# One program block for keys, values and forgetting attention, with the newest keys' maxima of heads 1 to 7 taken inside attention

## The chip, the cores and the metric

The kernel runs on all 8 cores of one Trainium2 chip. Every core runs the same program on its own slice of the sequence and computes 256 of the 2048 output rows; the cores exchange nothing. The metric is the device time of the slowest core in microseconds (us), lower is better.

Each core has five engines with queues of their own: PE multiplies matrices, DVE is the vector engine, ACT the scalar engine, POOL the general engine, and SP here only issues DMA transfers. An instruction waits on semaphores that other engines or finished transfers count up; within an engine everything goes in program order.

## The reference

The layer is a normalised input projection, window attention beside "forgetting attention" (FoX), an output projection, and a gated MLP with a short convolution. The change sits at the seam between making the keys and values and FoX:

```
def fox_mixer(q, k, v, log_f):
    F = jnp.cumsum(log_f, axis=1)
    ...
        s = einsum(q, k) * (d ** -0.5)
        s = s + (F[query] - F[key])
        s = where(kpos <= qpos, s, -inf)
        p = softmax(s)
        return einsum(p, v)
```

There are 8 FoX heads of 64 features, 2048 keys and, on each core, 256 own queries plus 2 halo rows (Q = 258). The softmax needs a shift per query. The kernel takes it from rough scores: one pass of rounded queries against rounded keys, with the key's F added, and the maximum over all keys. The exact scores come later and subtract that shift.

## The kernel before, in words

The work of a core goes in three parts. First come its own projections. Then keys and values are made for all 2048 positions (up to 341 us): 8 blocks of 256 positions, each as 32 quarters of matmuls, with the window attention of 8 heads and the rough FoX scores woven in. Then comes attention with the output projection and the MLP (341 us to the end). The first two parts are one `nc.Block()` program and the third is another. A Block ends for every engine at a branch, and the next one starts when a barrier has released all five engines.

Inside the second part a table `STEPS` gives, for each quarter (0 to LAST - 1 = 255, and H + 1 = 9 steps more), the side work that PE issues after that quarter's matmuls; DVE walks the same table. "X" is one tile of rough scores: `fox_rough(h, t)` on PE (L1331, and L1334 adds the causal mask for t = 13 to 15), then `fox_maximum(h, t)` on DVE (L1161), which adds the key's forget sum `negF8` and takes the maximum into `fox_top[h]`. After a head's 16 tiles its 258 maxima go through a transposition ("FT", L1341 on PE, `fox_column` L1169 and L1170 on DVE) and back ("FC", L1349 on PE, `fox_row` L1180 on DVE) into the row of `q_h1` that the exact scores use. Side results share three PSUM banks in turn, so a side matmul waits until DVE has read the one three turns back (`side_read`). The X of the last block, two tiles for each of 8 heads, can only follow that block's keys:

```
for n, (h, t) in enumerate((h, t) for h in range(H) for t in range(b * TB, (b + 1) * TB)):
    at = (b + 1) * CHUNKS * QUARTERS + 1 + 2 * n if b + 1 < NB else LAST - H + 1 + n
    STEPS[at].append(("X", h, t))
for kind, after in (("FT", (4, 6)), ("FC", (7, 9))):
    for h in range(2):
        STEPS[LAST - H + 1 + after[h]].append((kind, h, 0))
```

The last keys go through four engines: DVE scales them out of PSUM (L1065), ACT rounds them (`keys_high`, L969), POOL takes the remainder (`keys_low`, L879), and SP stores both parts to the DRAM tensor `k_parts` (`store_k`, L762). Head 0's keys, values and queries for attention are loaded before the part ends; its newest 256 keys and values come by `first_head_rest` (L792, L795). SP's last lines in the part wait for all these transfers. DVE's last two instructions finish `negF` (L1214, L1216), the bias that ACT adds in attention.

In the third part, heads go one after another, 16 key tiles each. For tile u PE issues the exact score (L1848, L1849, and L1851 for the mask) into one of five banks, ACT takes the exponential (L1534), and 7 tiles later PE weighs the values (L1863). SP's queue sets the order of the loads, and each line is issued after the one before it:

```
load_keys(1)
load_values(1)
for e in range(2):
    for tile, kind in ((more_hl[0:HD], 2), (more_hl[HD:P], 3), (more_h1[0:HD], 2)):
        sp.dma_start(...)                      # queries of heads 2 to 7, L1494
for h in range(2, H):
    load_keys(h)                               # L1479, waits for the scores of head h - 2
    load_values(h)                             # L1487, after a unit of w_out; waits until head h - 2 is weighed
```

A head's keys are three transfers of 512 KB, its values one of 512 KB. `load_values(1)` also waits for two of POOL's memsets (`made`). Head h + 1's maxima are transposed at tile 0 of head h (`tops`, L1825) and turned back at tile 7 (`row`, L1831), for heads 2 to 7. DVE does the division of the finished head (L1641, L1645) after that row.

## Time and profile before

| what | value |
|---|---|
| time, median of 2 runs | 693.92 us (693.49 to 694.34) |
| profiled execution, its own time | 692.58 us |
| span of its slowest core (core 1) | 691.1 us |
| spans of all cores | 680.7 to 691.1 us |
| PE busy, core 1 | 627.2 us, 91% |
| DVE, ACT, POOL busy | 450.5, 309.4, 102.4 us |
| read from and written to HBM | 83.80 MB, 16.47 MB |

The span runs from the first to the last instruction of the core; the execution's own time is 1.5 us longer. Lines such as L1479 are lines of this kernel. Shares of busy time are averages over parts with different limits, so the seam has to be read by itself.

### The profile page before, as it was taken

To read this page: it belongs to the slowest core of one execution; us is meant where nothing else is said; L and a number is where in the kernel's file an instruction comes from. 1 tells how busy PE (TensorE), PEld (TensorE's weight loads), DVE (VectorE), ACT (ScalarE), POOL (GpSimd) and SP (SyncE) were. 2 spreads that over 40 slices of the span, in tenths; PEclk is the share of its full clock that TensorE was granted. 3 is DMA by queue.
4 is the path that set the end of the run, shared out by engine and by line. 5 is a ranking of instruction groups with operands and counts; after the bars stand their busy time and mean duration, and the time that the engine had idled before them with its cause. 6 is when DMAs were issued, how large, how long until landed. Compare 5 with 4: busy or idle time off the path is not lost.

```text
span 691.1 us, 15025 instructions; the slowest of 8 cores (680.7 to 691.1 us)
## 1 busy us (share of the span) xinstructions
PE 627.2 (91%) x4653; PEld 596.4 (86%) x4653; DVE 450.5 (65%) x809; ACT 309.4 (45%) x564; POOL 102.4 (15%) x150
## 2 busy tenths in 40 slices
PE   3998898999998999999797999996999999999982
PEld 2888788999898899889686989996999999999981
DVE  3597447786668687665811224667697777777765
ACT  5564223334152432312254666555465555555552
POOL 1063422232222232224200000000000000000000
PEclk9999799999899999999789999998999999999997
DMA  8795794334142412117399999662256666666601
GB/s 230 245 291 129 141 181 154 125 92 127 48 131 75 142 52 77 48 48 155 91 210 214 202 217 228 198 196 83 61 161 179 186 183 186 187 181 185 175 1 62
DMA packets 58365, 101.51 MB, mean 147 GB/s; under 512 B 21328, under 2 KB 40976, under 8 KB 55920
## 3 DMA queue, kind: packets, MB, share of 16 engines
q1 hardware_dynamic: 58288, 100.55, 54.5%
q8 instruction: 41, 0.67, 0.4%
q14 instruction: 36, 0.29, 0.2%
HBM read 83.80 MB, written 16.47 MB: 145 GB/s over the span
## 4 chain that ended last, share of the span: by engine, by line
PE 40%; DVE 3%; DMA 2%; issue 2%; SPq 2%; ACT 1%; POOL 0%; DVEq 0%; ACTq 0%; POOLq 0%
PE all_banks L141 10%; PE all_banks L142 9%; PE all_banks L143 9%; PE all_banks L1863 7%; DMA all_parts<-k_parts 2%; PE all_banks L1848 2%; PE all_banks L1849 2%; SPq L1494 1%; DVE last_conv L1771 0%; DVE last_conv L1769 0%; DVE all_parts L1691 0%; PE all_banks L1851 0%; DVE last_mix L1813 0%; POOL all_parts L1519 0%; DVE last_mix L1724 0%
## 5 line engine op out<-in xcount | busy, mean ns | idle before, releaser
L1235 PE MATMUL all_banks<-all_parts,window_x_parts 128*128 128x260 f32 x768 | 110.6, 294 | 4.1 <-ACT all_raw L978 4.1
L141 PE MATMUL all_banks<-last_h_hi,all_parts 128*128 128x258 f32 x352 | 101.1, 287 | 7.4 <-DVE last_h_lo L1734 5.9
L1235 PEld LDWEIGHTS all_banks<-all_parts,window_x_parts 128*128 128x128 f32 x768 | 103.3, 199 | 4.5 <-issue 4.5
L142 PE MATMUL all_banks<-last_h_lo,all_parts 128*128 128x258 f32 x352 | 99.7, 283 | 0.0
L143 PE MATMUL all_banks<-last_h_hi,all_parts 128*128 128x258 f32 x352 | 99.5, 283 | 0.0
L1691 DVE TENSOR_TENSOR all_parts<-all_raw,all_parts 128x1024 fp32r<-128x1024 f32 x69 | 84.1, 1218 | 6.2 <-ACT all_parts L1546 5.9
L1863 PE MATMUL all_banks<-last_scratch,all_parts 128*128 128x258 f32 x256 | 79.3, 396 | 0.0
L1534 ACT ACTIVATE last_scratch<-all_banks,attention_negF 128x258 f32<-128x258 f32 x128 | 60.1, 477 | 40.3 <-PE all_banks L1849 32.2
L141 PE MATMUL all_banks<-window_x_parts,all_parts 128*128 128x256 f32 x256 | 74.6, 291 | 0.0
L1161 DVE SCALAR_TENSOR_TENSOR attention_fox_top<-all_banks,kv_negF,attention_fox_top 128x258 f32<-128x258 f32 x120 | 57.0, 481 | 26.5 <-PE all_banks L1331 21.4
L141 PEld LDWEIGHTS all_banks<-last_h_hi,all_parts 128*128 128x128 f32 x352 | 67.0, 190 | 8.2 <-issue 8.1
L1546 ACT ACTIVATE all_parts<-all_raw 128x1024 fp32r<-128x1024 f32 x69 | 72.2, 1047 | 0.0
L143 PE MATMUL all_banks<-window_x_parts,all_parts 128*128 128x256 f32 x256 | 72.1, 281 | 0.0
L142 PE MATMUL all_banks<-window_x_parts,all_parts 128*128 128x256 f32 x256 | 72.0, 281 | 0.0
L142 PEld LDWEIGHTS all_banks<-last_h_lo,all_parts 128*128 128x128 f32 x352 | 67.4, 192 | 0.0
L143 PEld LDWEIGHTS all_banks<-last_h_hi,all_parts 128*128 128x128 f32 x352 | 67.2, 191 | 0.0
L141 PE MATMUL all_banks<-last_m_hi,all_parts 128*128 128x256 f32 x176 | 49.4, 281 | 2.6 <-DVE last_m_lo L1782 2.6
L1331 PE MATMUL all_banks<-kv_fox_q,kv_k_hi 128*128 128x258 f32 x128 | 40.1, 316 | 11.8 <-DVE kv_scores_sb L1103 5.4
L142 PE MATMUL all_banks<-last_m_lo,all_parts 128*128 128x256 f32 x176 | 49.8, 283 | 0.0
L143 PE MATMUL all_banks<-last_m_hi,all_parts 128*128 128x256 f32 x176 | 49.7, 282 | 0.0
L1848 PE MATMUL all_banks<-last_q_hl,all_parts 128*128 128x258 f32 x96 | 46.0, 479 | 4.0 <-DMA all_parts<-k_parts 4.0
L141 PEld LDWEIGHTS all_banks<-window_x_parts,all_parts 128*128 128x128 f32 x256 | 48.3, 189 | 0.5 <-issue 0.2
(262 smaller groups left out, 1404.3 us busy)
## 6 DMA issues: line engine op xcount, KB each, us to landing
all_raw<-w_a SPq DMA_DIRECT2D x22, 512.0 KB, 3.9
all_raw<-w_g SPq DMA_DIRECT2D x22, 512.0 KB, 3.9
all_raw<-w_down SPq DMA_DIRECT2D x22, 512.0 KB, 3.8
all_parts<-k_parts SPq DMA_DIRECT2D x21, 512.0 KB, 8.3
all_raw<-w_own SPq DMA_DIRECT2D x10, 512.0 KB, 8.6
v_all<-all_raw SPq DMA_DIRECT2D x16, 260.0 KB, 2.3
window_x_block<-xT SPq DMA_DIRECT2D x4, 1024.0 KB, 6.4
all_raw<-xT SPq DMA_DIRECT2D x4, 1024.0 KB, 8.3
```

The lines of the kernel that those rows point to most:

```text
L141: nc.tensor.matmul(out, w_hi, x_hi, start=start, stop=False)
L142: nc.tensor.matmul(out, w_hi, x_lo, start=False, stop=False)
L143: return nc.tensor.matmul(out, w_lo, x_hi, start=False, stop=stop)
L1161: nc.vector.scalar_tensor_tensor(out, ps_s[:, turn % BANKS, 0:Q], negF8[:, t, h:h + 1], out, ALU.add, ALU.max).then_inc(side_read, 1)
L1235: i = nc.tensor.matmul(ps_v[:, e, 0:VH], x[:, b % 2, k, t * P:(t + 1) * P], w[:, k, e * VH:(e + 1) * VH], start=first, stop=last)
L1331: i = nc.tensor.matmul(out, k_hi[:, b % 2, h // 2, t % TB * P:(t % TB + 1) * P], fox_q[:, h], start=True, stop=not masked)
L1534: nc.scalar.activation(prob[:, u % RING], ps_s[:, u % SCORES, 0:Q], ACT.Exp, scale=SCALE, bias=negF[:, t, h:h + 1]).then_inc(exp_done, 1)
L1546: nc.scalar.activation(w_hi[n % PARTS], raw[:, n % RAWS], ACT.Copy).then_inc(w_hi_done, 1)
L1691: nc.vector.tensor_tensor(w_lo[n % PARTS], raw[:, n % RAWS], w_hi[n % PARTS].bitcast(F32), ALU.subtract).then_inc(w_lo_done, 1)
L1848: nc.tensor.matmul(out, k_hh[h % 2][:, keys], q_hl(h), start=True, stop=False)
L1849: i = nc.tensor.matmul(out, k_l1[h % 2][0:HD + 1, keys], q_h1(h), start=False, stop=not masked)
L1863: nc.tensor.matmul(out, value[h % 2][:, t].bitcast(F32), prob[:, u % RING], start=t == 0, stop=t == NT - 1).then_inc(weighted, 1)
```

## The change

The third part no longer opens a Block. Its five programs are returned as functions, and each engine calls its own at the end of its program in the second part; explicit waits stand where the barrier stood. The table keeps the last block's X for head 0 alone, and "FT" and "FC" for head 0. The 14 other X (heads 1 to 7, tiles 14 and 15) become `late_rough` on PE and `late_maximum` on DVE, at tiles 3 and 5 of the head before; they use PSUM bank 7, which the transpositions use too. Head h + 1's `tops` moves from tile 0 to tile 8 and its `row` from tile 7 to tile 11, and head 1 is now among them. The split of the window heads' output (L1651, L1653) moves behind head 1's row on DVE. Head 0's newest keys and values get semaphores of their own, for which PE waits at tile 14.

The diff without lines that only change their indentation, cut to its core:

```
-def own_and_keys_and_values(nc, c, dram, R1, win, fox):
+def own_and_keys_and_values(nc, c, dram, R1, win, fox, last):
...
-            STEPS[at].append(("X", h, t))
-    for kind, after in (("FT", (4, 6)), ("FC", (7, 9))):
-        for h in range(2):
-            STEPS[LAST - H + 1 + after[h]].append((kind, h, 0))
+            if b + 1 < NB or h == 0:
+                STEPS[at].append(("X", h, t))
+    STEPS[LAST - H + 5].append(("FT", 0, 0))
+    STEPS[LAST - H + 7].append(("FC", 0, 0))
...
                 for i in range(2):
                     sp.wait_ge(k_out[i], 32 * NB)
                     sp.wait_ge(v_out[i], 16 * NB)
...
+                sp.wait_ge(k_done, NB * 2)
+                sp.wait_ge(weighted, H)
+                sp.wait_ge(biased, H)
+                sp.wait_ge(k_lo_done, NB * 2)
+                sp.wait_ge(lo_done, NB * KD)
+                last["sync"](sp)
...
+                pool.wait_ge(k_done, NB * 2)
+                pool.wait_ge(weighted, H)
+                pool.wait_ge(k_lo_done, NB * 2)
+                pool.wait_ge(sums_done, NT)
+                last["gpsimd"](pool)
...
+                act.wait_ge(sums_done, NT + 2)
+                last["scalar"](act)
...
+                last["vector"](dve)
...
+                pe.wait_ge(side_read, len(TURN))
+                pe.wait_ge(o_done, H)
+                last["tensor"](pe)
...
-        with nc.Block() as block:
-            @block.sync
-            def _(sp):
+        def sync(sp):
...
+            def late_maximum(h, e):
+                dve.wait_ge(late_scored, 2 * (h - 1) + e + 1)
+                if e:
+                    dve.wait_ge(late_read, 2 * (h - 1) + 1)
+                top = c["fox_top"][:, h]
+                nc.vector.scalar_tensor_tensor(top, ps_t[:, 0:Q], fox["negF8"][:, BLOCK_T0 + e, h:h + 1], top,
+                                               ALU.add, ALU.max).then_inc(late_read, 1)
...
-            split_output(0, 2)
-            split_output(2, 2)
             for h in range(H):
-                if 2 <= h + 1 < H:
+                if h + 1 < H:
+                    late_maximum(h + 1, 0)
+                    late_maximum(h + 1, 1)
                     column(h + 1)
                     row(h + 1)
+                if h == 0:
+                    split_output(0, 2)
+                    split_output(2, 2)
...
+            def late_rough(h, e):
+                if e:
+                    pe.wait_ge(late_read, 2 * (h - 1) + 1)
+                elif h > 1:
+                    pe.wait_ge(row_done, h - 1)
...
+                out = ps_t[:, 0:Q]
+                nc.tensor.matmul(out, fox["k_hi"][:, h // 2, e * P:(e + 1) * P], fox["queries"][:, h], start=True, stop=False)
+                nc.tensor.matmul(out, c["eye"][:], c["causal"][:, BLOCK_T0 + e - NT + WT], start=False, stop=True).then_inc(late_scored, 1)
...
             def tops(h):
-                if h > 2:
-                    pe.wait_ge(row_done, h - 2)
+                pe.wait_ge(late_read, 2 * h)
...
+                if u == 0:
+                    pe.wait_ge(fox["keys_in"], 16 * 3)
+                    pe.wait_ge(fox["q_in"], 16 * 6)
+                    pe.wait_ge(fox["ones_done"], 2)
+                if u == 3:
+                    pe.wait_ge(fox["k_copied"], NB * 2)
+                if u == BLOCK_T0:
+                    pe.wait_ge(fox["late_keys_in"], 16 * 3)
...
-                    if 2 <= h + 1 < H:
-                        if t == 0:
+                    if h + 1 < H:
+                        if t in (3, 5):
+                            late_rough(h + 1, (t - 3) // 2)
+                        if t == 8:
                             tops(h + 1)
-                        if t == 7:
+                        if t == 11:
                             row(h + 1)
```

How the order moves is seen at three places. On PE before, the end of the keys and values is a run of X pairs (the last of the eleven that follow the last keys stands here), then the Block's end, the barrier, and head 0's first score:

```order
L1331 MATMUL all_banks<-kv_fox_q,kv_k_hi 128x258 [waits kv_fox_q_in,kv_k_hi_done,kv_side_read,first_causal_ready]
L1334 MATMUL all_banks<-attention_causal,all_eye 128x258
L737 UNCONDITIONAL_BRANCH
L1819 UNCONDITIONAL_BRANCH [waits barrier_Pool_Activation_PE_DVE_SP_release]
L1848 MATMUL all_banks<-all_parts 128x258
L1849 MATMUL all_banks<-all_parts 128x258
```

On PE after the change, head 0's X and "FC" follow the last keys, and the first score follows them directly. In this kernel L1349 and L1352 are the X, L1367 and L1368 the "FC", L1896 and L1897 the score:

```order
L1349 MATMUL all_banks<-kv_fox_q,kv_k_hi 128x258 [waits kv_fox_q_in,kv_k_hi_done,kv_side_read,first_causal_ready]
L1352 MATMUL all_banks<-attention_causal,all_eye 128x258
L1367 MATMUL all_banks<-all_ident,kv_col 1x128 [waits kv_side_read]
L1367 MATMUL all_banks<-all_ident,kv_col 1x128
L1368 MATMUL all_banks<-all_ident,kv_col_halo 1x2
L1896 MATMUL all_banks<-all_parts 128x258 [waits kv_side_read,kv_o_done,all_fox_keys_in,all_fox_q_in,kv_ones_done]
L1897 MATMUL all_banks<-all_parts 128x258
```

Ten X pairs, those of head 3, tile 14, to head 7, tile 15, are gone from between, with head 1's transpositions; the other four, of heads 1 and 2, are gone from among the last keys' matmuls ahead of this piece. The barrier has become a wait of the first score on `kv_side_read`, `kv_o_done` and the transfers for head 0.

On SP before, the last store of keys is followed by the Block's waits, the barrier, and head 1's loads:

```order
L762 DMA k_parts<-kv_k_hi 128x2x256 [waits kv_k_lo_done]
L762 DMA k_parts<-kv_k_lo 128x2x256
L737 UNCONDITIONAL_BRANCH [waits kv_k_out0,kv_v_out0,kv_k_out1,kv_v_out1,all_fox_keys_in,all_fox_values_in,all_fox_q_in]
L1472 UNCONDITIONAL_BRANCH [waits barrier_Pool_Activation_PE_DVE_SP_release]
L1479 DMA all_parts<-k_parts 64x2048 x3
L1487 DMA all_parts<-v_all 128x16x64 [waits last_made]
```

On SP after the change, head 1's keys wait for the stores and the second part's engines by name:

```order
L765 DMA k_parts<-kv_k_hi 128x2x256 [waits kv_k_lo_done]
L765 DMA k_parts<-kv_k_lo 128x2x256
L1499 DMA all_parts<-k_parts 64x2048 [waits kv_k_out0,kv_v_out0,kv_k_out1,kv_v_out1,all_fox_late_keys_in,all_fox_late_values_in,all_fox_values_in,all_fox_q_in,kv_k_done,kv_weighted,kv_biased,kv_k_lo_done,first_x_lo_done]
L1499 DMA all_parts<-k_parts 64x2048 x2
L1507 DMA all_parts<-v_all 128x16x64 [waits last_made]
L1514 DMA last_q_hl<-q_parts 64x3x258 x2
```

The two branches are gone, and no wait of SP is on DVE's or PE's last instruction any more (`kv_k_done` is PE's last key matmul).

On PE inside attention, before, a score pair (L1848, L1849) is followed by the weighing (L1863) alone at most tiles. After the change, tile 3 of head 1 reads as follows, with the late rough score of head 2 as L1858 and L1859 and the weighing as L1915; tile 5 is alike but for the wait, which is on DVE's reading of the first:

```order
L1896 MATMUL all_banks<-all_parts 128x258 [waits last_exp_done]
L1897 MATMUL all_banks<-all_parts 128x258
L1858 MATMUL all_banks<-kv_fox_q,kv_k_hi 128x258 [waits last_row_done]
L1859 MATMUL all_banks<-attention_causal,all_eye 128x258
L1915 MATMUL all_banks<-last_scratch,all_parts 128x258 [waits last_exp_done]
```

Two more matmuls now stand between the score and the weighing at each of these tiles, in heads 0 to 6.

## Rows read from the trace of the kernel before

**Rows 1.** Stages of core 1: from:to, length, busy by engine (count), clock, DMA share, GB/s

```profile
331.00:341.30 10.30, 6.64 (x33) 4.57 (x32) 8.04 (x20) 0.63 (x1) 1.26 (x1) 0.79 0.17 56
...
343.20:370.20 27.00, 22.95 (x119) 20.08 (x118) 5.26 (x10) 14.74 (x33) 1.45 (x3) 0.86 1.03 210
376.00:450.00 74.00, 74.00 (x453) 66.86 (x452) 31.69 (x51) 44.46 (x93) 0.00 (x0) 1.00 0.91 212
```

**Rows 2.** Timeline, all engines, 329 to 345 us: start, duration, engine, line, [idle before <-releaser]

```profile
329.04 0.41 PE L1341 MATMUL all_banks<-all_ident,attention_fox_top 128*128 128x128 f32 x2 [0.39 <-DVE attention_fox_top L1161]
...
331.40 0.69 DVE L1065 TENSOR_TENSOR all_raw<-all_banks,kv_inv_bc 128x512 f32<-128x512 f32 x1 [0.22 <-PE all_banks L143]
...
333.13 1.26 POOL L879 TENSOR_TENSOR kv_k_lo<-all_raw,kv_k_hi 128x512 fp32r<-128x512 f32 x1 [8.06 <-ACT kv_k_hi L969]
...
334.87 0.47 SPq L762 DMA_DIRECT2D k_parts<-kv_k_lo  x1
...
340.72 0.29 DVE L1216 TENSOR_TENSOR attention_negF<-attention_negF,all_core 128x128 f32<-128x128 f32 x1
...
341.30 1.73 SPq L1479 DMA_DIRECT2D all_parts<-k_parts  x3
...
341.34 0.55 PE L1848 MATMUL all_banks<-all_parts 128*128 128x258 f32 x1 [1.59 <-PEq L737]
...
343.49 1.94 ACT L1534 ACTIVATE last_scratch<-all_banks,attention_negF 128x258 f32<-128x258 f32 x5
...
344.36 0.37 SPq L1487 DMA_DIRECT2D all_parts<-v_all  x1
```

**Rows 3.** DMA issues, 334.8 to 335.5 us: count, KB each, us to landing

```profile
k_parts<-kv_k_lo SPq DMA_DIRECT2D x1, 256.0 KB, 2.5
```

**Rows 4.** The chain that ended last, in order of time, 355 to 371 us

```profile
356.63 13.60 DMA all_parts<-k_parts
```

**Rows 5.** Timeline of PE, two masked X pairs in a row

```profile
325.90 0.28 PE L1331 MATMUL all_banks<-kv_fox_q,kv_k_hi 128*128 128x258 f32 x1
...
326.13 0.29 PE L1331 MATMUL all_banks<-kv_fox_q,kv_k_hi 128*128 128x258 f32 x1
```

**Rows 6.** Timeline of PE, 365 to 384 us: the seam of heads 1 and 2

```profile
370.47 0.36 PE L1848 MATMUL all_banks<-last_q_hl,all_parts 128*128 128x258 f32 x1 [4.03 <-DMA all_parts<-k_parts]
...
370.78 0.39 PE L1825 MATMUL all_banks<-all_ident,attention_fox_top 128*128 128x128 f32 x2
...
371.54 0.78 PE L1848 MATMUL all_banks<-last_q_hl,all_parts 128*128 128x258 f32 x1
...
372.82 0.78 PE L1848 MATMUL all_banks<-last_q_hl,all_parts 128*128 128x258 f32 x1
...
376.39 0.47 PE L1848 MATMUL all_banks<-last_q_hl,all_parts 128*128 128x258 f32 x1
...
377.07 0.47 PE L1848 MATMUL all_banks<-last_q_hl,all_parts 128*128 128x258 f32 x1
```

**Rows 7.** Timeline of PE, 384 to 409 us: tile 0 of heads 3 and 4

```profile
384.44 0.39 PE L1825 MATMUL all_banks<-all_ident,attention_fox_top 128*128 128x128 f32 x2
396.52 0.38 PE L1825 MATMUL all_banks<-all_ident,attention_fox_top 128*128 128x128 f32 x2
```

**Rows 8.** Timeline of PE on core 5: tile 0 of heads 2 and 3

```profile
368.49 0.63 PE L1825 MATMUL all_banks<-all_ident,attention_fox_top 128*128 128x128 f32 x2
...
382.92 0.38 PE L1825 MATMUL all_banks<-all_ident,attention_fox_top 128*128 128x128 f32 x2
```

**Rows 9.** PE alone, core 1: from:to, length, busy (count), clock, DMA share, GB/s

```profile
75.00:84.00 9.00, 8.94 (x41) 0.50 0.52 101
```

**Rows 10.** Timeline of DVE, 396 to 412 us: a finished head's division and split

```profile
403.02 1.79 DVE L1641 RECIPROCAL last_rec<-all_banks 64x129 f32<-64x129 f32 x2
404.92 0.42 DVE L1645 TENSOR_TENSOR all_oT<-all_banks,last_rec 64x258 f32<-64x258 f32 x1
...
405.84 0.43 DVE L1653 TENSOR_TENSOR last_o_lo<-all_oT,last_o_hi 128x258 fp32r<-128x258 f32 x1
```

More of the change, by code:

```diff
@@ L717, in own_and_keys_and_values @@
         weighted, rec_done, o_done = m.sem("weighted"), m.sem("rec_done"), m.sem("o_done")
+        fox |= {"queries": fox_q, "k_hi": k_hi[:, (NB - 1) % 2], "negF8": negF8, "k_hi_done": k_hi_done, "k_copied": k_copied,
+                "ones_done": ones_done}
         head_kv = lambda h: h // (H // KVH)
@@ L791, in first_head_rest @@
                                        (fox["k_l1"][0][0:HD, last], k_lo[0:HD, 0, 0])):
-                        sp.dma_start(tile.bitcast(F32), part.bitcast(F32)).then_inc(fox["keys_in"], 16)
+                        sp.dma_start(tile.bitcast(F32), part.bitcast(F32)).then_inc(fox["late_keys_in"], 16)
                     sp.wait_ge(v_copied, NT)
                     for t in range(TB):
-                        sp.dma_start(fox["value"][0][:, BLOCK_T0 + t, 0:HD].bitcast(F32), v_st[:, t, 0:HD]).then_inc(fox["values_in"], 16)
+                        sp.dma_start(fox["value"][0][:, BLOCK_T0 + t, 0:HD].bitcast(F32), v_st[:, t, 0:HD]).then_inc(fox["late_values_in"], 16)
                 queries_stored(sp)
@@ L828, in _ @@
                     sp.wait_ge(v_out[i], 16 * NB)
-                sp.wait_ge(fox["keys_in"], 16 * 6)
-                sp.wait_ge(fox["values_in"], 16 * (1 + TB))
+                sp.wait_ge(fox["late_keys_in"], 16 * 3)
+                sp.wait_ge(fox["late_values_in"], 16 * TB)
+                sp.wait_ge(fox["values_in"], 16)
                 sp.wait_ge(fox["q_in"], 16 * 6)
+                sp.wait_ge(k_done, NB * 2)
[4 more added lines that the diff above has]
+                last["sync"](sp)
             @block.gpsimd
@@ L1440, in forgetting_attention_and_mlp @@
         placed, made = m.sem("placed"), m.sem("made")
+        late_scored, late_read = m.sem("late_scored"), m.sem("late_read")
         k_in = [m.sem(f"k_in{i}") for i in range(2)]
@@ new lines, in sync, with load_keys, load_values @@
+        def sync(sp):
+            def load_keys(h):
+                if h >= 2:
+                    sp.wait_ge(scored, (h - 1) * NT)
+                for tile, part in ((k_hh[h % 2][0:HD], 0), (k_hh[h % 2][HD:P], 0), (k_l1[h % 2][0:HD], 1)):
+                    sp.dma_start(tile.bitcast(F32), dram["k_parts"][part, h // 2, half_of(h)]).then_inc(k_in[h % 2], 16)
+            def load_values(h):
+                if h >= 2:
+                    sp.wait_ge(weighted, (h - 1) * NT)
+                else:
+                    sp.wait_ge(made, 2)
+                sp.dma_start(value[h % 2][:, :, 0:HD].bitcast(F32),
+                             dram["v_all"].rearrange("t p n -> p t n")[:, :, h * HD:(h + 1) * HD]).then_inc(v_in[h % 2], 16)
+            load_keys(1)
+            load_values(1)
+            for e in range(2):
+                for tile, kind in ((more_hl[0:HD], 2), (more_hl[HD:P], 3), (more_h1[0:HD], 2)):
+                    sp.dma_start(tile.rearrange("p (j e) q -> p e j q", e=2)[:, e].bitcast(F32),
+                                 dram["q_parts"][kind, e * HD:(e + 1) * HD, 1:]).then_inc(placed, 16)
+            for h in range(2, H):
+                load_keys(h)
+                for n in range((h - 2) * RAWS // (H - 2), (h - 1) * RAWS // (H - 2)):
+                    sp.dma_start(raw[:, n], dram["w_out"][n]).then_inc(w_in[n], 16)
+                load_values(h)
+            sp.wait_ge(placed, 16 * 6)
+            sp.dma_start(x1[:], dram["x_own"][:, :, QW:WIN]).then_inc(x_in, 16)
+            sp.dma_start(tap_sb[:], dram["taps"]).then_inc(taps_in, 16)
+            for n, (kind, j) in enumerate(STREAM):
+                if n < RAWS:
+                    continue
+                sp.wait_ge(w_lo_done, n - RAWS + 1)
+                source = {"out": dram["w_out"], "a": dram["w_a"], "g": dram["w_g"], "down": dram["w_down"]}[kind][j]
+                sp.dma_start(raw[:, n % RAWS], source).then_inc(w_in[n % RAWS], 16)
+            for i in range(4):
+                sp.wait_ge(y_added, i + 1)
+                sp.dma_start(dram["out"][:, 2 * i:2 * i + 2], x1[:, 2 * i:2 * i + 2, HALO:]).then_inc(stored, 16)
+            sp.wait_ge(stored, 64)
@@ L1974, in build_program @@
+    return {"sync": sync, "gpsimd": gpsimd, "scalar": scalar, "vector": vector, "tensor": tensor}
 def build_program(shapes):
@@ L2004, in build_program @@
                   "after": a.sb("after", [P, NT, H]), "total": a.sb("total", [P, NT, H]), "negF": a.sb("negF", [P, NT, H]), "F_ref8": a.sb("F_ref8", [P, H])}
+            last = forgetting_attention_and_mlp(nc, c, dram, R1, fox)
             with ExitStack() as window:
@@ L2013, in build_program @@
                                 c["raw"][:, BLOCK_AT:BLOCK_AT + KD * BLK].rearrange("p (k n) -> p k n", k=KD)]
-                own_and_keys_and_values(nc, c, dram, R1, win, fox)
-            forgetting_attention_and_mlp(nc, c, dram, R1, fox)
+                own_and_keys_and_values(nc, c, dram, R1, win, fox, last)
     return nc
```

814 lines of the change are left out of this document (391 added, 423 removed).

## The prediction

> **What bounds the kernel now.** I read four views in this order: the table of stages, the timeline of all engines at the seam, the DMA issues, and the chain that ended last.
>
> The stages show that the seam is loose and attention is tight. From 331.00 to 341.30 us PE is busy for 6.64 of 10.30 us and the DMA engines for 0.17 of the time; from 376 to 450 us PE is busy for all of 74.00 us [rows 1]. So time taken off PE inside attention's later heads counts in full, and so does time added to it. Between lies a third regime: from 343.20 to 370.20 us the DMA share is 1.03, that is, the 16 engines have no room left [rows 1]. The chain that ended last follows the DMA there and not PE: the last of head 2's three key transfers, issued at 356.63, is under way for 13.60 us [rows 4], and PE waits 4.03 us for it before head 2's first score at 370.47 [rows 6]. All that PE does in heads 0 and 1 is therefore covered: whatever it gains there, it waits longer at 370.
>
> What starts this chain is SP's first load of head 1's keys at 341.30 [rows 2]. From that to the landing at 370.23 (356.63 and 13.60) are 28.9 us of transfers that follow one another: head 1's keys and values, the queries of six heads, head 2's keys. SP could not issue earlier because the Block ended with its slowest engine, DVE, whose last instruction starts at 340.72 and takes 0.29. The keys themselves had been ready long before: the last store begins to issue at 334.87 [rows 2] and lands 2.5 us later, at 337.4 [rows 3].
>
> **The change part by part.** The sum is made for core 1 of the profiled execution (692.58 us, span 691.1), which lies 1.34 us under the median of 693.92; I carry the difference over to the median.
>
> *The start of the loads.* SP now waits for the stores and no longer for DVE's last instruction. In the old order the stores land at 337.4. They also come earlier, since eight of the removed matmuls stood among the last keys' matmuls. Two masked X pairs start 0.23 us apart [rows 5], so four pairs are 0.9 us. The FT of head 0 idled 0.39 us for a DVE maximum [rows 2]; in the new order the maxima of heads 1 and 2 no longer stand before the one it waits for, so I take this off too. From there the chain is as it was: DVE copy at 331.40, POOL remainder at 333.13, store [rows 2]; none of these was held up by anything but its predecessor. So head 1's keys are issued at 337.4 - 0.9 - 0.4 = 336.1 instead of 341.3, which is 5.2 us earlier. The bounds: 3.9 if the chain does not move up, and 6.5 if SP's wait for POOL's memsets (head 1's values were issued only at 344.36, about 1.3 us after the keys' issues ended at 343.03) also cost the stream something. I take 5.2, because the DMA engines had the three key transfers to do meanwhile.
>
> *What the earlier first score brings.* DVE still has its copy of the last keys, one maximum, head 0's row and `negF`, so I estimate PE's first score at 332 instead of 341.34 [rows 2]. Head 0 and head 1 then end near 359: two heads of 12.08 us (below), 0.9 for their four late pairs, and about 2 us until ACT's first exponential, which before starts 2.15 us after the first score (343.49 and 341.34) [rows 2]. Head 2's keys land at 370.2 - 5.2 = 365.0. So the nine us saved here become a wait of about 6 us, and are worth nothing beyond the 5.2. For the same reason the four late pairs of heads 1 and 2, head 1's transpositions in head 0, DVE's later split of the window heads, and POOL's memsets beside it cost nothing. Without that cover the pairs would be 4 x 0.23 = 0.9 us and the transpositions twice about 0.4 [rows 6].
>
> *The moved rough scores.* The pairs of heads 3 to 7 run in heads 2 to 6, where PE has no gap [rows 1]. Ten pairs of 0.23 to 0.24 us are +2.4 us. They were free before only in the sense that the seam's 10.30 us was PE's wait for DVE. The lower bound is half of that, should a pair hide behind the weight loads between score and weighing; the upper bound is in a rival below. DVE's two maxima per head run beside PE, as does the move of `tops` and `row` by eight and four tiles: the row is due only at the next head's tile 0.
>
> *The clock after the wait.* The granted clock falls when PE waits. After the 4.03 us wait head 2's tiles start 1.28 us apart (371.54, 372.82), where they later take 0.68 (376.39, 377.07) [rows 6]; from tile 0 of head 2 to tile 0 of head 3 are 13.66 us (370.78 to 384.44), where an undisturbed head takes 12.08 (384.44 to 396.52) [rows 6, 7]. So the slower level, 1.2 GHz, costs 1.6 us here. Core 5 lost 14.43 - 12.08 = 2.35 us (368.49 to 382.92) [rows 8]. The longest slow stretch behind a wait is 75 to 84 us: nine us at clock 0.50 with PE busy throughout [rows 9]. At the paces above, 1.28 against 0.68, nine slow us would lose 4.2 us. With a wait of 6 instead of 4 us I take core 5's price, +0.8 over core 1's; the bounds are 0 and +2.7.
>
> The Trainium skill, "TensorE: Matmul & The Clock Gate", section "HAM oscillation — how this bites in real kernels", has a rule that speaks against this change: a matmul kernel whose waits for DMA are long is throttled in the wait and begins the next piece cold. By that rule alone a wait that only moves and grows gains nothing at its end and is paid again in clock; rows 6 agree that it is paid once already.
>
> *Sum.* -5.2 + 2.4 + 0.8 = -2.0 us. From 692.58 that gives 690.6; from the median, 693.9 - 2.0 = **691.9 us**. With the bounds together the case runs from -6.5 + 1.2 + 0 = -5.3 to -3.9 + 2.4 + 2.7 = +1.2, that is 688.6 to 695.1.
>
> **The rivals.**
>
> *The loads are hidden after all.* If the 28.9 us shrink, since PE and the loads now overlap differently, head 2 begins when PE gets there: about 359 instead of 370.47, and with no slow tiles. That is -11.5 - 1.6 + 2.4 = -10.7, or 683.2. For it speaks SP's idle gap before 344.36 [rows 2]; against it the DMA share of 1.03 over 27 us with 210 GB/s moved [rows 1]. Bytes and engines stay the same.
>
> *The shared bank becomes a wait.* This one ends slower. `late_rough` for tile 15, and then `tops`, wait on DVE's reading of bank 7. DVE now reaches a head's maxima only after the division and split that begin behind the former head's row: from 403.02 to the split's end at 406.27, 3.3 us [rows 10]. From tile 11 to tile 3 of the next head are eight tiles of 0.68, 5.4 us, so there should be 2 us to spare. If DVE is later than that, PE stands still in five heads, and none of it is covered. It decides from 0.4 us a head on (2.0 over five heads); with 1 us a head the sum is +3.0, or 696.9.
>
> *The change does not do what it says.* If the loads start no earlier, since a store's landing or another of SP's new waits comes as late as DVE did, only the moved matmuls are left: +2.4, or 696.3. The landing at 337.4 [rows 3] speaks against it.
>
> **How the numbers follow.** The forecast has 0.72, the hidden loads 0.10, the shared bank 0.12, no earlier loads 0.06. The forecast's own range is 688.6 to 695.1. For 8 times in 10 I go a little beyond it to both sides, 687.0 to 695.5: that takes in the weaker forms of the three rivals and leaves out their full prices. 2% of 693.9 is 13.9 us, about what a measurement of this kernel can tell from no change. No case reaches that, so within 2% has 0.96, and 0.02 go to either side for sums of several mishaps or gains.
>
> **What would show it.** In the changed kernel's profile SP should issue head 1's keys near 336, and PE start its first score near 332. PE should wait for head 2's keys for 5 to 7 us and start head 2 near 365. A head from 3 to 5 should take about 12.5 instead of 12.08 us, with no wait of PE on DVE between heads 2 and 7. The prediction is wrong if head 2 starts before 362 (the DMA was no bound), after 368 (the loads did not move), or if the heads grow by clearly more or less than 0.5 us.

## The result and the profile after

The changed kernel takes 688.47 us (median of 11 runs, 685.81 to 690.65), the kernel before, run beside it on the same chip, 693.51 us (10 runs). The ratio is 0.9928 with a 95% interval of 0.9910 to 0.9945, that is 5.0 us less (3.8 to 6.2). This is under 2%, and inside the range given for 8 times in 10 (687.0 to 695.5 us), but two and a half times the predicted gain of 2.0 us and close to the lower bound of the forecast's sum (-5.3). Some executions of either kernel have a die at a lower granted clock and take several per cent longer; all ratios here leave them out.

The profiled execution takes 688.34 us, and its slowest core is core 2 (span 686.8 us; the eight spans run from 677.7 to 686.8, before from 680.7 to 691.1). The timeline of core 2 at the seam, all engines, as in [rows 2]; columns as there:

```profile
327.02 0.28 PE L143 MATMUL all_banks<-window_x_parts,all_parts 128*128 128x256 f32 x1
...
327.48 0.69 DVE L1082 TENSOR_TENSOR all_raw<-all_banks,kv_inv_bc 128x512 f32<-128x512 f32 x1 [0.75 <-PE all_banks L143]
...
328.83 0.48 DVE L1197 TENSOR_SCALAR all_parts<-all_banks,attention_F_ref 1x258 fp32r<-1x258 f32 x1 [0.18 <-DVE attention_F_ref L1194]
329.20 1.28 POOL L889 TENSOR_TENSOR kv_k_lo<-all_raw,kv_k_hi 128x512 fp32r<-128x512 f32 x1 [6.42 <-ACT kv_k_hi L984]
329.33 1.29 DVE L1231 TENSOR_TENSOR attention_negF<-attention_negF,attention_after 128x128 f32<-128x128 f32 x1
...
329.87 0.36 PE L1896 MATMUL all_banks<-all_parts 128*128 128x258 f32 x1 [2.03 <-DVE all_parts L1197]
...
330.73 0.29 DVE L1233 TENSOR_TENSOR attention_negF<-attention_negF,all_core 128x128 f32<-128x128 f32 x1
...
330.96 0.47 SPq L765 DMA_DIRECT2D k_parts<-kv_k_lo  x1
...
334.96 2.34 SPq L1499 DMA_DIRECT2D all_parts<-k_parts  x3
...
337.41 0.53 SPq L1507 DMA_DIRECT2D all_parts<-v_all  x1
```

The last matmul of the keys is the one at 327.02. PE's first score now follows it by under 3 us (329.87); before, it came at 341.34 [rows 2]. SP issues head 1's keys at 334.96 instead of 341.30, while PE is deep in head 0. (These are different cores: the last key matmul ended at 327.3 here and at 331.2 in [rows 2], so 3.9 of these 6.3 us are not the loads' own.) SP no longer waits for DVE but for the last store, issued at 330.96. The DMA issues of that stretch give its landing (count, KB, us from issue to landing), to set beside [rows 3]:

```profile
k_parts<-kv_k_lo SPq DMA_DIRECT2D x1, 256.0 KB, 3.4
```

So the store lands at 334.4, and SP is there half a us later. The chain that ended last, in order of time, as in [rows 4]:

```profile
337.98 7.25 SPq L1514
...
348.60 0.56 SPq L1499
349.20 0.60 SPq L1499
349.84 14.10 DMA all_parts<-k_parts
```

It is the same chain as before: SP issues the queries, then head 2's keys, and the last of these is under way for 14.10 us (13.60 before). PE meets it twice. The timeline of PE where head 1 begins, and then where head 2 begins, as in [rows 6, 7]:

```profile
346.10 0.55 PE L1896 MATMUL all_banks<-all_parts 128*128 128x258 f32 x1 [4.90 <-DMA all_parts<-k_parts]
...
347.16 0.78 PE L1896 MATMUL all_banks<-all_parts 128*128 128x258 f32 x1
...
348.45 0.78 PE L1896 MATMUL all_banks<-all_parts 128*128 128x258 f32 x1
```

```profile
364.18 0.36 PE L1896 MATMUL all_banks<-last_q_hl,all_parts 128*128 128x258 f32 x1 [2.93 <-DMA all_parts<-k_parts]
...
365.94 0.78 PE L1896 MATMUL all_banks<-last_q_hl,all_parts 128*128 128x258 f32 x1
...
367.23 0.78 PE L1896 MATMUL all_banks<-last_q_hl,all_parts 128*128 128x258 f32 x1
...
369.30 0.48 PE L1896 MATMUL all_banks<-last_q_hl,all_parts 128*128 128x258 f32 x1
...
372.01 0.39 PE L1864 MATMUL all_banks<-all_ident,attention_fox_top 128*128 128x128 f32 x2
...
384.56 0.38 PE L1864 MATMUL all_banks<-all_ident,attention_fox_top 128*128 128x128 f32 x2
```

The single wait of [rows 6] has become two: 4.90 us before head 1's first score and 2.93 us before head 2's. After each the tiles start 1.29 us apart (347.16 and 348.45; 365.94 and 367.23), as they did after the one wait before (1.28). The transpositions of two following heads are 12.55 us apart (372.01 and 384.56); before it was 12.08 [rows 7]. All that PE waits for from 325 to 460 us on core 2 (us in total, times, longest):

```profile
PE all_banks L1896 <- DMA all_parts<-k_parts: 7.8, 2, 4.9
PE all_banks L1896 <- DVE all_parts L1197: 2.0, 1, 2.0
```

The stages of core 2, columns as in [rows 1]:

```profile
331.00:334.00 3.00, 3.00 (x15) 2.86 (x14) 0.99 (x3) 2.58 (x7) 2.64 (x4) 0.50 0.54 177
...
346.00:350.40 4.40, 4.30 (x14) 3.78 (x15) 0.00 (x0) 1.43 (x3) 0.00 (x0) 0.50 1.07 197
```

```profile
337.00:364.20 27.20, 19.37 (x104) 16.58 (x101) 6.91 (x13) 10.11 (x22) 0.00 (x0) 0.87 1.03 205
364.20:376.00 11.80, 11.80 (x63) 10.43 (x63) 2.58 (x6) 5.84 (x13) 0.00 (x0) 0.86 1.01 218
376.00:436.00 60.00, 60.00 (x369) 54.29 (x368) 25.14 (x47) 37.20 (x79) 0.00 (x0) 1.00 0.94 209
```

The stream from 337 to 364 us is as full as before (DMA share 1.03, 205 GB/s, before 1.03 and 210). PE is busy all the time from 376 to 436 us. The clock's lower level (0.50) appears at 331 to 334 and at 346 to 350, that is in heads 0 and 1, behind which PE waits for the stream anyway, and once more, for a few tiles, after 364.18.

### The profile page after: what moved, and what is told of

It is laid out like the page before. It is cut to its first block, busy times and chain, and to the rows that moved or that the text cites. A ratio compares the mean times of both kernels' runs of the same rounds, so it can differ in the third digit from the quotient of the medians.

```text
span 686.8 us, 14971 instructions; the slowest of 8 cores (677.7 to 686.8 us)
## 1 busy us (share of the span) xinstructions
PE 622.8 (91%) x4653; PEld 592.9 (86%) x4653; DVE 450.9 (66%) x809; ACT 308.8 (45%) x563; POOL 102.2 (15%) x150
## 4 chain that ended last, share of the span: by engine, by line
PE 74%; DVE 7%; issue 5%; DMA 5%; ACT 3%; SPq 3%; POOL 1%; DVEq 1%; ACTq 0%; POOLq 0%
PE all_banks L141 14%; PE all_banks L142 13%; PE all_banks L143 13%; PE all_banks L1253 11%; PE all_banks L1915 7%; PE all_banks L1349 2%; DMA all_parts<-k_parts 2%; PE all_banks L1896 2%; PE all_banks L1897 2%; SPq L1514 2%; DMA attention_fox_top<-x_own 1%; DMA window_x_block<-xT 1%; PE all_banks L1333 1%; PE all_banks L572 1%; DVE kv_rec_and_sink L1160 1%
## 5 line engine op out<-in xcount | busy, mean ns | idle before, releaser
L1253 PE MATMUL all_banks<-all_parts,window_x_parts 128*128 128x260 f32 x768 | 107.1, 288 | 4.1 <-ACT all_raw L993 4.1
L1253 PEld LDWEIGHTS all_banks<-all_parts,window_x_parts 128*128 128x128 f32 x768 | 99.8, 193 | 4.5 <-issue 4.5
L1915 PE MATMUL all_banks<-last_scratch,all_parts 128*128 128x258 f32 x256 | 78.9, 395 | 0.0
L1178 DVE SCALAR_TENSOR_TENSOR attention_fox_top<-all_banks,kv_negF,attention_fox_top 128x258 f32<-128x258 f32 x106 | 50.6, 481 | 23.5 <-PE all_banks L1349 19.3
L141 PEld LDWEIGHTS all_banks<-window_x_parts,all_parts 128*128 128x128 f32 x256 | 48.3, 189 | 1.9 <-issue 1.7
L1896 PE MATMUL all_banks<-last_q_hl,all_parts 128*128 128x258 f32 x96 | 46.0, 479 | 2.9 <-DMA all_parts<-k_parts 2.9
L142 PEld LDWEIGHTS all_banks<-window_x_parts,all_parts 128*128 128x128 f32 x256 | 48.3, 189 | 0.2
```

Source lines behind the costliest of these rows:

```text
L141: nc.tensor.matmul(out, w_hi, x_hi, start=start, stop=False)
L142: nc.tensor.matmul(out, w_hi, x_lo, start=False, stop=False)
L1178: nc.vector.scalar_tensor_tensor(out, ps_s[:, turn % BANKS, 0:Q], negF8[:, t, h:h + 1], out, ALU.add, ALU.max).then_inc(side_read, 1)
L1253: i = nc.tensor.matmul(ps_v[:, e, 0:VH], x[:, b % 2, k, t * P:(t + 1) * P], w[:, k, e * VH:(e + 1) * VH], start=first, stop=last)
L1896: nc.tensor.matmul(out, k_hh[h % 2][:, keys], q_hl(h), start=True, stop=False)
L1915: nc.tensor.matmul(out, value[h % 2][:, t].bitcast(F32), prob[:, u % RING], start=t == 0, stop=t == NT - 1).then_inc(weighted, 1)
```

## Where the time went: eight cores side by side

One core of one execution says little, since the last key matmul itself varies by a few us from core to core. So each kernel's profiled execution is cut, on every core, at four points read from the timelines: the end of the last key matmul; SP's first issue of head 1's keys; PE's first score of head 2; the end of attention's matmuls. Means over the eight cores, in us (the first column counts from the span's start, the second and third from the last key matmul):

| kernel | last key matmul | SP issues head 1's keys | PE's first score | head 2's first score | from there to the end of attention | rest | mean span |
|---|---|---|---|---|---|---|---|
| before | 329.5 | +10.0 | +10.1 | +37.7 | 76.05 | 244.0 | 687.2 |
| changed | 327.2 | +7.7 | +2.6 | +34.7 | 77.62 | 243.5 | 683.0 |
| e1 | 328.2 | +7.5 | +11.5 | +34.9 | 75.67 | 243.5 | 682.3 |
| e2 | 327.4 | +7.3 | +7.7 | +34.5 | 77.91 | 244.2 | 684.0 |
| e3 | 327.1 | +9.7 | +2.6 | +36.1 | 77.60 | 243.4 | 684.2 |
| e12 | 327.4 | +14.3 | +2.6 | +40.3 | 77.11 | 244.2 | 689.0 |
| e4 | 328.4 | +7.4 | +2.6 | +34.3 | 75.67 | 243.5 | 681.9 |
| e6 | 326.2 | +0.7 | +2.6 | +29.4 | 78.02 | 244.1 | 677.8 |
| e7 | 329.5 | +0.3 | +11.5 | +33.8 | 75.32 | 244.0 | 682.6 |
| e9 | 327.2 | +1.0 | +2.6 | +27.4 | 79.19 | 243.8 | 677.6 |

From before to changed: -2.2 at the last key matmul, -2.4 until the loads start, -0.7 until head 2, +1.6 from there to the end of attention, -0.5 in the rest: -4.2 us of mean span, within the timed interval.

## The experiments

The theory (L): the time follows SP's first load of head 1's keys; the change helps because it frees SP from DVE's late end. The main rival (P): the gain is PE's earlier first score. A second one (M): the merged Block is the whole gain. The runs fell on several chips with different absolute times, so only ratios to the kernel before, run beside each on the same chip, are compared. Diffs are against the changed kernel.

**e1 and e11: one Block, with the maxima where they were.** 

```diff
-            if b + 1 < NB or h == 0:
-                STEPS[at].append(("X", h, t))
-    STEPS[LAST - H + 5].append(("FT", 0, 0))
-    STEPS[LAST - H + 7].append(("FC", 0, 0))
+            STEPS[at].append(("X", h, t))
+    for kind, after in (("FT", (4, 6)), ("FC", (7, 9))):
+        for h in range(2):
+            STEPS[LAST - H + 1 + after[h]].append((kind, h, 0))
...
-                if h + 1 < H:
-                    late_maximum(h + 1, 0)
-                    late_maximum(h + 1, 1)
...
```

> One block of programs as in the changed kernel, but all of the last block's rough scores stay where they were, behind the last keys, and the transpositions at tiles 0 and 7. Theory L (the time follows the start of SP's loads for head 1): SP no longer waits for DVE, so the loads start when the stores have landed, some 2.4 us earlier than before against the last key matmul (7.7 us after it instead of 10.1), while heads keep 12.07 us: about 691 us, 2.4 us faster than before. Rival P (the time follows PE's first score): PE still waits for DVE's last maxima, its first score comes about 1 us earlier: about 692.5 us. Rival M (the merged block is the whole gain): 688.5 us, like the changed kernel.

Measured: ratio 0.9940 (0.9923 to 0.9957). On core 1 the timeline of SP shows the last store and, 3.9 us behind it, the loads:

```profile
332.51 0.47 SPq L765 DMA_DIRECT2D k_parts<-kv_k_lo  x1
336.42 2.65 SPq L1499 DMA_DIRECT2D all_parts<-k_parts  x3
```

PE's first score is even later than before (+11.5), and yet most of the gain is there. Dropping the barrier alone lets SP go when its stores have landed, and heads 0 and 1 stay covered. The gain, 4.2 us (3.0 to 5.3), is above the 2.4 that L expected; in this pair of traces the last key matmul came 1.2 us earlier, though the work ahead of it is as before. By the time alone M would fit as well; e2 and e8 decide on it.

> The merged block with the maxima left in place, once more, beside the others. Theory L2: attention ends 110.5 us after the last key matmul here and 112.4 in the changed kernel, whose last key matmul comes 1.3 us earlier, so the two are within 1 us of each other, 0.993 to 0.994 of the kernel before. Rival (moving the maxima brings its own gain): 2 us or more slower than the changed kernel's 0.993, at 0.996 or above.

Measured: 0.9952 (0.9934 to 0.9971), the same as e1 within the intervals, and too wide to choose between the expectation (up to 0.994) and its rival (0.996).

**e2 and e8: the maxima moved, but two Blocks with the barrier between.**

```diff
-                last["sync"](sp)
-                last["sync"](sp)
...
+        with nc.Block() as block:
+            @block.sync
+            def _(sp):
+                last["sync"](sp)
```

(and so for each of the five engines)

> The newest keys' maxima of heads 1 to 7 inside attention as in the changed kernel, but attention is again a Block of its own behind a barrier. Theory L: the barrier opens when the last store has landed, so SP's loads start within 0.5 us of the changed kernel's, although PE's first score comes about 5 us later (behind the landing instead of behind DVE's last row); heads 0 and 1 are covered by the loads: about 689 us, 0 to 0.7 us slower than the changed kernel. Rival P: 5 us slower than the changed kernel, about 693.5 us. Rival M: the gain is gone, 693.5 us.

Measured: 0.9963 (0.9943 to 0.9982). So a gain is left, 2.6 us, where M expected none; against the changed kernel's 0.9928, which was not measured beside it, 2.4 us are missing (0.6 to 4.2), where L expected at most 0.7. On core 1, SP's loads and PE's first score:

```profile
333.08 1.73 SPq L1515 DMA_DIRECT2D all_parts<-k_parts  x3
```

```profile
333.48 0.55 PE L1912 MATMUL all_banks<-all_parts 128*128 128x258 f32 x1 [6.83 <-PEq L740]
```

PE waits 6.83 us at the end of its Block, and by the table that costs nothing: head 2 starts as in the changed kernel. Run again beside a repetition of the changed kernel:

> The changed kernel unaltered, as the anchor for its companions in this call: 0.993 of the kernel before, about 5 us faster.

Measured: 0.9928 (0.9905 to 0.9950).

> The moved maxima with attention as a Block of its own, once more, beside the changed kernel on the same chip. Against the last key matmul the traces have both at the same attention end (112.4 and 112.3 us), so theory L2 expects 0 to 1 us slower than the changed kernel; rival M (the missing barrier is worth more than the traces show): over 2 us slower.

Measured: 0.9923 (0.9898 to 0.9947). Side by side on one chip nothing is missing. The two runs of each kernel together leave 1.4 us for the missing barrier once the maxima are moved, with an interval that just includes nothing. M is refuted: each of the two parts alone brings most of the gain (3 to 4 us for e1 and e11, 2.6 and 5.3 for e2 and e8), and they don't add. Rival P is refuted from both sides: a score 5 us later (e2, e8) and one 9 us later (e1, e11) keep the gain, or nearly.

**e3 and e12: the changed kernel with the loads held back.** SP waits until PE has scored 12, or all 16, tiles of head 0.

```diff
+            sp.wait_ge(scored, 12)
             load_keys(1)
```

> The changed kernel, but SP holds head 1's loads until 12 of head 0's tiles are scored, some 5 us later than now; PE's programs are untouched. Theory L: all of it comes back at head 2's first score, about 5 us slower than the changed kernel, 693 to 694 us; less by what the waits of 1 to 3 us before head 2 leave uncovered is not to be expected, since they are waits for the same loads. Rival P: under 1 us slower.

Measured: 0.9997 (0.9975 to 1.0020); the whole gain is gone. The loads came only 2.0 us later in the mean (+9.7 for +7.7, where 5 us were expected), since PE is quick with 12 tiles, and the end of attention 1.35 us later. They start about where they start before (+10.0), and with that the earlier first score, the earlier last key matmul and the moved pairs together gain nothing in the times. The times lost more (about 4.8 us, interval about 2) than the one trace shows. The second run was made to settle the size:

> The changed kernel, with SP issuing head 1's keys only when PE has scored all 16 tiles of head 0 (e3 waited for 12, which put the keys' issue 9.7 us after the last key matmul in the mean of the cores, against 7.7 in the changed kernel). At the pace of e3 that is about 12.1 us after the last key matmul, 4.4 later than in the changed kernel and 2.1 later than in the kernel before. Theory L (the time follows the start of the loads): head 2's first score and the end of attention come 3 to 4.4 us later after the last key matmul than in the changed kernel (112.3 to 115.3 or more), and the ratio to the kernel before is 0.997 to 1.003. If the loads' start mattered only up to the point that e3 reached, the end of attention stays at e3's 113.7 and the ratio near 0.995. Rival P (PE's earlier first score is the gain): the ratio stays at 0.993 and the end of attention at 112.3.

Measured: 1.0019 (0.9983 to 1.0054). The loads came 6.7 us later than in the changed kernel (+14.3), more than expected, and the end of attention 5.1 us later; the ratios are 6.3 us apart. Here trace and time agree: of each us that the loads lose, about three quarters reach the end. This is L by itself, with neither Block nor maxima touched. What PE waits for on core 1:

```profile
PE all_banks L1897 <- DMA all_parts<-k_parts: 10.7, 2, 9.8
PE all_banks L1897 <- DVE all_parts L1197: 2.0, 1, 2.0
```

and the clock (columns as in [rows 1]):

```profile
350.00:355.00 5.00, 4.81 (x20) 4.33 (x21) 0.29 (x1) 1.91 (x4) 0.00 (x0) 0.63 1.19 214
365.00:378.00 13.00, 12.53 (x78) 11.31 (x78) 4.61 (x10) 7.15 (x15) 0.00 (x0) 1.00 1.09 243
```

The wait of 9.8 us before head 1 is followed by slow tiles (clock 0.63 in the first 5 us), but they lie in head 1, under the stream; head 2 runs at 1.00. From head 2's start to the end of attention it takes 77.11 us in the mean, less than any other kernel that has all the moved pairs. So the long wait costs no clock that counts.

**e4: the price of the moved pairs.** The rough scores of the newest 256 keys of heads 3 to 7 are left out (a constant tile stands in for them in the shift), so PE has no late pairs in heads 2 to 6.

```diff
...
-                        if t in (3, 5):
+                        if t in (3, 5) and h < 2:
                             late_rough(h + 1, (t - 3) // 2)
```

> The changed kernel without the ten late rough scores of heads 3 to 7 on PE: for these heads the shift takes the newest 256 keys' rough scores as zero (mask and forget sum are kept), so DVE's instructions stay and PE's twenty matmuls go. Theory L with the price of 0.46 us a head as the profile after has it (12.52 against 12.06 us): 2.3 us faster than the changed kernel, about 686.2 us. Rival: the pairs are hidden by the loads or given back by longer waits before head 2: no difference.

Measured: 0.9925 (0.9897 to 0.9953). The trace shows the price: from head 2's start to the end 75.67 instead of 77.62 us, and from the last key matmul to the end of attention 109.9 instead of 112.3, -2.4. Expected were 2.3 us. The times can't tell this from the changed kernel's 0.9928; the last key matmul came 1.2 us later in this execution, and the interval is 4 us wide.

**e6: the loads earlier still.** Heads 0 to 3 need only the first half of the stored keys, not the last store. So head 1's keys can go right behind the last key matmul, ahead of the last store, and head 4's keys wait for that store.

```diff
+                sp.wait_ge(k_done, NB * 2)
+                sp.wait_ge(k_out[0], 32 * NB)
+                last["keys"](sp)
...
+                if h == 4:
+                    sp.wait_ge(*fox["k_stored"])
...
-            load_keys(1)
```

> The changed kernel, but head 1's three key transfers are issued as soon as the last key matmul is done, ahead of the last store, since heads 0 to 3 do not need that store; the wait for it stands before head 4's keys. Theory L2 (loads and PE's heads 0 and 1 race to head 2's first score; in the changed kernel the loads lose): the loads start about 7 us earlier, the waits before heads 1 and 2 all but go, and head 2 starts some 30.5 us after the last key matmul, where PE now arrives, instead of 34.7: about 4 us faster than the changed kernel. Rival (the 1 to 3 us before head 2 are all there is to gain): at most 2 us faster.

Measured: 0.9886 (0.9859 to 0.9913), the lowest of all, 2.9 us under the changed kernel on the same chip (e5: 0.9928; about 4 us were expected), though the ends of the two intervals still overlap. In the trace the loads start 6.9 us earlier than in the changed kernel and head 2 starts 5.3 us earlier, three quarters again; the end of attention comes 4.9 us earlier. SP on core 1 (keys, last store, values, head 2's keys):

```profile
324.21 1.72 SPq L1497 DMA_DIRECT2D all_parts<-k_parts  x3
327.33 0.37 SPq L765 DMA_DIRECT2D k_parts<-kv_k_hi  x1
327.74 0.47 SPq L765 DMA_DIRECT2D k_parts<-kv_k_lo  x1
330.39 0.36 SPq L1515 DMA_DIRECT2D all_parts<-v_all  x1
...
338.61 1.78 SPq L1507 DMA_DIRECT2D all_parts<-k_parts  x3
```

**e7: the same early keys with the maxima where they were** (e1 and e6 together).

> The merged block without moved maxima, with the same earlier loads of head 1's keys. Theory L2: here PE's first score comes 11.5 us after the last key matmul, so PE arrives at head 2 some 34 us after it whatever the loads do, and only its waits of 0.7 to 1.9 us go: 0 to 1 us faster than the merged block alone, and 3 to 4 us slower than the changed kernel with early loads. Rival L (loads alone decide): as fast as that one or faster, since its heads are 0.46 us shorter.

Measured: 0.9905 (0.9884 to 0.9925). On core 1 the last thing PE waits for before head 2 is no DMA any more, but DVE at its first score:

```profile
341.69 0.55 PE L1900 MATMUL all_banks<-all_parts 128*128 128x258 f32 x1 [1.26 <-DVE attention_fox_top L1180]
```

None of the eight cores has a DMA wait there. Head 2 starts 33.8 us after the last key matmul, where e6 starts it after 29.4: with the loads out of the way, PE's late first score (+11.5) is the bound, and only now does moving the maxima pay on PE, too. But by the end of attention e7 has made up 2.7 us of this, mostly since its heads are shorter without the late pairs (75.32 instead of 78.02 us). In time the two are not apart (0.9905 and 0.9886), where 3 to 4 us were expected.

**e9 and e10: fewer queries ahead of head 2's keys.** SP issues the queries of six heads between head 1's values and head 2's keys, 10.6 us of the chain (337.98 to 348.60 above). Here only those of the next two heads go ahead, the rest behind head 2's keys; e9 does it on e6, e10 on the changed kernel. In both the loads of `w_out` move one head later as well.

```diff
...
+            queries(slice(0, 1), placed)
             for h in range(2, H):
                 load_keys(h)
...
+                if h == 2:
+                    queries(slice(1, 3), more_placed)
```

> The kernel with early keys of head 1, and fewer bytes ahead of head 2's keys: only the queries of heads 2 and 3 are loaded there (0.39 of 1.16 MB), those of heads 4 to 7 follow head 2's values, and the units of w_out move one head later. Theory L2: 0.77 MB at about 200 GB/s are 4 us, more than the waits of 1.4 to 4.5 us that were left before head 2; they go, and with them the slow first tiles of head 2 on the slow cores (up to 6 us): 3 to 4 us faster than with early keys alone, about 0.983 to 0.984 of the kernel before. Rival (what is taken from head 2's wait returns before heads 3 to 5, since the transfers run without a gap): no faster than with early keys alone.

Measured: 0.9889 (0.9865 to 0.9913), no better than e6, where 0.983 to 0.984 was expected: the rival came true. Head 2 starts 2.1 us earlier after the last key matmul (27.4), no core waits for its keys any more, but seven of eight cores wait for head 3's, 1.0 to 2.2 us, as the timeline of PE on core 7 shows at head 3's first score:

```profile
365.50 0.36 PE L1909 MATMUL all_banks<-last_q_hl,all_parts 128*128 128x258 f32 x1 [2.08 <-DMA all_parts<-k_parts]
```

From head 2's start to the end of attention it then takes 79.19 instead of 78.02 us. Over half of the gain is given back.

> The changed kernel with the queries split in this way and the old start of head 1's loads. Theory L2: the waits before head 2 (0 to 3 us) go, those before head 1's keys (3 to 6 us) stay: 1 to 2 us faster than the changed kernel, about 0.990 of the kernel before. Rival: no difference.

Measured: 0.9938 (0.9914 to 0.9962), with only two runs of it left; no better than the changed kernel, where 0.990 was expected. SP's first load to head 2's first score shrinks from 27.0 to 25.3 us; four cores then wait for head 3's keys, up to 2.46 us, and from head 2 to the end it takes 78.16 instead of 77.62 us. The stream is full; what is moved back in it is missed later.

## Why the prediction came out as it did, by its own steps

**The bound: right.** The chain is SP's loads for head 1 and what follows them, not PE. e3 and e12 hold only the loads back and lose the time, e6 brings only the loads forward and moves head 2 up; each us of the loads' start is worth about three quarters of one at the end. In the mean of the cores head 2's first score moved from 367.2 to 361.9 us, -5.3, where the sum had -5.2. But its terms were not sized right, and that they come to nearly the same total is luck.

**The start of the loads: mis-sized.** The sum let the store land 2.5 us after its issue and SP start at once. Measured on core 2 are 3.4 us and another half us: 4.0 us from 330.96 to 334.96. So the loads gain 2.4 us after the last key matmul, not 3.9 (341.3 to 337.4). On the other side the last key matmul moved up by 2.2 us in this pair, where 1.3 was taken (0.9 for the pairs, 0.4 for the FT stall); over the profiled executions of the four kernels with the old order of side work there (before, e1, e7, e11) and of the ten with the new one the means are 328.9 and 327.1, 1.8 apart, and single executions of one order differ by up to 2.4. No run isolates this term.

**The stream of 28.9 us stays: nearly.** From the first load to head 2 it is 27.7 us in the mean before and 27.0 after. The prediction had offered SP's pause before head 1's values as a cause of a shorter stream. It isn't: in e2 the pause is still there (keys issued from 333.08 for 1.73, values at 336.04, 1.2 us idle), and e2 needs 27.1 us. What makes up the 0.7 us stays open.

**One wait of 6 us before head 2: failed.** The first score itself came about where it was put: 2.6 us after the last key matmul, where 332 on core 1 meant 2.1. But PE was through with head 0 before head 1's keys were there. The step took only head 2's keys as late and forgot that head 1's come by the same stream, whose start gained less than PE's. In the mean PE waits 4.1 us before head 1 and 1.5 before head 2. Their sum, 5.6, is in the predicted 5 to 7, the place isn't. The limits of 362 and 368 were set for core 1 at a last key matmul that ended at 331.2; core 2 of the changed kernel starts head 2 at 364.18, but cores whose keys end earlier start it before 362 (core 1 at 359.68).

**The clock: wrong sign, and the largest miss.** A longer wait before head 2 was to cost +0.8 (and at most 2.6, as 4.2 less 1.6 comes to, not 2.7). Without any slow tiles the time from head 2's start to the end of attention is 74.65 us with the old heads (e1 core 2: 74.66) and 77.05 with the new (changed kernel, cores 4 and 7). The means are 76.05 and 77.62, so slow tiles cost 1.40 before and 0.57 after: -0.8. Head 2's wait got shorter (1.5 us in the mean, 3.2 before), not longer, and the slow tiles behind head 1's wait lie under the stream. e12 shows it in the extreme: about 10 us of waiting before head 1 and 77.11 us from head 2's start. The rule cited ahead from the Trainium skill, "TensorE: Matmul & The Clock Gate", section "HAM oscillation — how this bites in real kernels", that the piece behind a long DMA wait begins cold, is what rows 346.00 to 350.40 show at clock 0.50. By it alone the change would have been paid in time as well; the measurement decides that only the wait in front of the uncovered piece is.

**The moved rough scores: right.** 77.05 less 74.65 is 2.40, ten pairs at 0.24 us, as predicted, and 2.4 us is what e4 takes back between the last key matmul and the end of attention. The heads are 12.55 instead of about 12.5 us. From the first score to 460 us PE waits for nothing but the two key transfers.

**The rivals.** The shared bank never became a wait. The loads do start earlier. The hidden loads are seen on one of eight cores of the changed kernel (core 3 reaches head 2 with no DMA wait), and on all eight only in e7, where the loads start 7 us earlier.

**The rest.** From the end of attention on nothing was changed, and that part is 0.5 us shorter; among kernels that are the same there it runs from 243.2 to 244.5 us, so this is left as chance. With the terms as measured, -2.2 - 2.4 - 0.7 + 2.4 - 0.8 - 0.5 = -4.2 us, against the -5.0 timed (3.8 to 6.2); the sum ahead had -2.0, and 1.6 of the 2.2 between them is the clock.

## What to carry to other kernels

When a stage waits for a full DMA stream, look for what holds back the stream's first issue; here a DMA-issuing engine stood behind a barrier for an engine whose result it didn't need, and either getting rid of the barrier or emptying the late engine freed it, so the two together brought little more than one. Price a clock dip by what lies behind it: a wait that moves in front of covered work takes its slow tiles along for nothing. And when a faster engine is to wait somewhere, ask for each transfer in the order of the stream whether it is the first that comes late.

## What was not expected of the hardware

The same 256 KB store, the last one of the keys, takes 2.5 to 2.8 us to land on the eight cores before, and 3.1 to 3.7 in the changed kernel; 2.5 to 4.0 in e1, 2.5 to 3.4 in e2. What it depends on was not tried.

DVE's first of the two `negF` additions (L1231) takes 1.29 us in the changed kernel, beside POOL's subtraction of 1.28 us (329.20). Before, with POOL idle, the same instruction took 0.28 us (the timeline of DVE, core 1 of the kernel before):

```profile
340.34 0.28 DVE L1214 TENSOR_TENSOR attention_negF<-attention_negF,attention_after 128x128 f32<-128x128 f32 x1
```

The second addition runs beside POOL's memset (330.66 to 332.47) and takes 0.29. This agrees with a rule of the Trainium skill, "SBUF — State Buffer", section "Who interferes with whom": a vector instruction with two operands in SBUF is held up by a GpSimd instruction that reads SBUF, not by one that only writes. Here it delays only ACT's first exponential, in head 0, behind which PE waits for the stream anyway.
